# Layer 1's modulation matmuls as bf16 passes over halves made in place in two buffers

### Which function is being tuned?

```python
silu_c = jax.nn.silu(c)          # (1, 1024)
silu_cc = jax.nn.silu(c_ctx)     # (1024,)
for layer in range(DEPTH):       # DEPTH = 2
    m_l = split(silu_c @ ada_w[layer] + ada_b[layer], 6)    # ada_w: (2, 1024, 6144)
    m_c = split(silu_cc @ ada_w[layer] + ada_b[layer], 6)
    h = rmsnorm(x) * (1 + m[1]) + m[0]
    x = x + m[2] * (three_mixers(h @ w_in[layer]) @ w_out[layer])
    h2 = rmsnorm(x) * (1 + m[4]) + m[3]
    # layer 0: dense SwiGLU, (silu(h2 @ w1) * (h2 @ w3)) @ w2, width 2816
    # layer 1: two of eight experts of that form for each latent token
    x = x + m[5] * channel_mixer(h2)
```

### Which lines change?

- Layer 1's pieces are no longer multiplied in f32. The upper 16 bits of each f32 word are read in place as a bf16 high half (stride of two), and VectorE writes the low half, raw minus high, over the lower 16 bits of the same words (`dve_ada_halve`, one instruction of 128x4096 for each piece).
- The silu'd vectors are split once into four bf16 columns, high and low (`SCP`); TensorE multiplies them with both halves, 16 bf16 matmuls a piece in place of 8 in f32. The selection matrices that spread the results now add a high and a low row.
- The pieces go by turns through R1 and a second buffer, Z, and each is loaded one place earlier.
- VectorE makes the halves at chunk 1, behind the split of the next tile, or at chunk 2 where a tile has two pieces: piece 0 in tile 0, piece 1 in tile 1, 2 and 3 in tile 2, 4 in 3, 5 in 4, 6 in 5, 7 in 6, 8 and 9 in 7, 10 in 8, 11 in 9.
- A semaphore of the recurrent mixer is merged with another that counts behind it; its waits keep their meaning.

```diff
@@ constants
-            sel[32 * g + r, r] = 1
-            sel8[32 * g + r, 2 * g + r] = 1
+            sel[[32 * g + r, 32 * g + 2 + r], r] = 1
+            sel8[[32 * g + r, 32 * g + 2 + r], 2 * g + r] = 1
...
+        SCP = BYTES[:, 1024:1536].bitcast(BF16).rearrange("p (k c) -> p k c", c=32)
...
-                  "E2": A(24, KC, 512),
+                  "E2": A(24, KC, 512), "Z": A(0, KC, 512),
...
-        free = {6: ("norm_tp", KC)}
+        free = {6: ("norm_tp", KC), 8: ("out_mm", 2 * NT)}
...
-        FFN_LOADS += [(0 if j == 0 else 40 * j // 12, 1, ("ada", 1, j)) for j in range(12)]
+        FFN_LOADS += [(0 if j < 2 else 40 * (j - 1) // 12, 1, ("ada", 1, j)) for j in range(12)]
...
-                    place = {"w1": "R0", "w3": "R0", "ada": "R1", "w2": f"R{n % 2}"}[key[0]]
+                    place = {"w1": "R0", "w3": "R0", "ada": ("R1", "Z")[n % 2], "w2": f"R{n % 2}"}[key[0]]
...
+        def ada_halves(v):
+
+            v = v.rearrange("p k n -> p (k n)").bitcast(BF16).rearrange("p (k n two) -> p k n two", n=2048, two=2)
+            return v[:, :, :, 1], v[:, :, :, 0]
+
+        def dve_ada_halve(dve, j):
+
+            raw = raw_full(dve, ("ada", 1, j))
+            hi, lo = ada_halves(raw)
+            dve.tensor_tensor(lo, ada_view(raw), hi, ALU.subtract).then_inc(S("ada_halved"), 1)
+
+        def dve_silu_parts(dve):
+            dve.wait_ge(S("sc_ready"), 1)
+            dve.wait_ge(S("filled"), 3)
+            dve.tensor_copy(SCP[:, :, 0:2], SC[:, :, 0:2]).then_inc(S("filled"), 1)
+            dve.wait_ge(S("filled"), 4)
+            dve.tensor_tensor(SCP[:, :, 2:4], SC[:, :, 0:2], SCP[:, :, 0:2], ALU.subtract).then_inc(S("ada_halved"), 1)
...
-            w = ada_view(raw_full(pe, ("ada", L, j)))
             ps = B(ADA_ACC)
+            if L == 0:
+                parts_of, c = [ada_view(raw_full(pe, ("ada", L, j)))], SC
+            else:
+                pe.wait_ge(S("ada_halved"), j + 2)
+                parts_of, c = ada_halves(items["ada", L, j]["raw"]), SCP
...
             for n in range(2):
-                for g in range(4):
-                    mm = pe.matmul(ps[32 * g:32 * g + 32, :], SC[:, 2 * kk + n, :], w[:, n, 512 * g:512 * g + 512],
-                                   start=kk == 0 and n == 0, stop=kk == 3 and n == 1)
+                for w in parts_of:
+                    for g in range(4):
+                        mm = pe.matmul(ps[32 * g:32 * g + 32, :], c[:, 2 * kk + n, :], w[:, n, 512 * g:512 * g + 512],
+                                       start=kk == 0 and n == 0 and w is parts_of[0],
+                                       stop=kk == 3 and n == 1 and w is parts_of[-1])
...
+        HALVES_DUE = {("w1", 0): (0,)}
+        for j in range(1, 12):
+            HALVES_DUE.setdefault(SPLIT_ITEMS[(40 * (j + 1) // 12 - 2) // 4], []).append(j)
+
         def dve_ffn(dve):
...
                     if c == 1:
                         dve_split(dve, SPLIT_ITEMS[SPLIT_ITEMS.index(key) + 1])
+                        if HALVES_DUE.get(key, ())[:1]:
+                            dve_ada_halve(dve, HALVES_DUE[key][0])
+                    if c == 2 and HALVES_DUE.get(key, ())[1:]:
+                        dve_ada_halve(dve, HALVES_DUE[key][1])
```

More of the change, by code:

```diff
@@ L241, in trunk @@
             for d in range(2):
-                in_layer0.update({f"h{d}{p}_qp": 1, f"h{d}{p}_upd": 3 * len(LEVELS)})
+                in_layer0.update({f"h{d}{p}_upd": 1 + 3 * len(LEVELS)})
         for step in ("s", "mx", "nb", "exp", "r", "ratio", "p", "pt", "at", "pv", "o"):
@@ L253, in trunk @@
         RAW_AT = {"R0": A(129, KC, 512), "R1": A(145, KC, 512), "E0": A(40, KC, 512), "E1": A(72, KC, 512),
-                  "E2": A(24, KC, 512),
+                  "E2": A(24, KC, 512), "Z": A(0, KC, 512),
                   "H0": A(129, KC // 2, 512), "H1": A(137, KC // 2, 512)}
-        BLOCKS = {"R0": (0, 1), "R1": (2, 3), "E0": (4,), "E1": (5,), "E2": (6,), "H0": (0,), "H1": (1,)}
-        free = {6: ("norm_tp", KC)}
+        BLOCKS = {"R0": (0, 1), "R1": (2, 3), "E0": (4,), "E1": (5,), "E2": (6,), "Z": (8,), "H0": (0,), "H1": (1,)}
+        free = {6: ("norm_tp", KC), 8: ("out_mm", 2 * NT)}
         loads = {place: 0 for place in RAW_AT}
@@ L486, in pe_ada_spread @@
             else:
-                rows = slice(32 * g, 32 * g + 2)
+                rows = slice(32 * g, 32 * g + 4)
                 sel = K[rows, K_AT[K_SELT] + P * r:K_AT[K_SELT] + P * r + P]
@@ L882, in hgrn_queries @@
             eng.tensor_tensor(QP[d][:, PAIRS[p], a:], Q[:, PAIRS[p], a:], FG[d][:, PAIRS[p], a:],
-                              ALU.mult).then_inc(S(f"h{d}{p}_qp"), 1)
+                              ALU.mult).then_inc(S(f"h{d}{p}_upd"), 1)
         def hgrn_double(eng, L, d, p, n_level):
@@ L899, in hgrn_double @@
             eng.wait_ge(S(f"h{p}_mm"), since(L, f"h{p}_mm") + n_level + 2)
-            eng.wait_ge(S(n + "qp"), since(L, n + "qp") + 1)
-            if n_level:
-                eng.wait_ge(S(n + "upd"), since(L, n + "upd") + 3 * n_level)
+            eng.wait_ge(S(n + "upd"), since(L, n + "upd") + 1 + 3 * n_level)
             for g in range(2):
@@ L927, in act_cross_keys @@
                 if n_level:
-                    act.wait_ge(S(f"h{d}{p}_upd"), since(L, f"h{d}{p}_upd") + 3 * n_level)
+                    act.wait_ge(S(f"h{d}{p}_upd"), since(L, f"h{d}{p}_upd") + 1 + 3 * n_level)
                 def halves(v):
@@ L945, in pe_levels @@
                             n = f"h{d}{p}_"
[L946 to L949, removed]
+                            pe.wait_ge(S(n + "upd"), since(L, n + "upd") + 1 + 3 * n_level)
                         pe.wait_ge(S(f"h{p}_keys"), since(L, f"h{p}_keys") + 2 * n_level + 2)
@@ L1032, in dve_mix @@
             dve_norm_first(dve, L)
+            if L == 0:
+                dve_silu_parts(dve)
             dve_proj_first(dve, L)
@@ L1047, in pe_states @@
                 for d in range(2):
-                    pe.wait_ge(S(f"h{d}{p}_upd"), since(L, f"h{d}{p}_upd") + 3 * len(LEVELS))
+                    pe.wait_ge(S(f"h{d}{p}_upd"), since(L, f"h{d}{p}_upd") + 1 + 3 * len(LEVELS))
             for i in range(3):
@@ L2143, in dve_fill @@
             dve.memset(NEGH[:, :], -0.5).then_inc(S("filled"), 1)
+            dve.memset(SCP[:, :, :], 0.0).then_inc(S("filled"), 1)
             dve.wait_ge(S("rows_turned"), 1)
```

### What does the profiler show before the change?

One profiled execution on the slowest core, in us unless ns is written; L12 is line 12 of the kernel. 1 busy time (PEld: TensorE's weight loads), 2 busy tenths in 40 slices (PEclk: granted clock), 3 DMA queues, 4 the chain that ended last, 5 costly groups with the idle time before them and its releaser, 6 DMA issues.

```text
span 1838.2 us, 34033 instructions
## 1 busy us (share of the span) xinstructions
PE 1769.7 (96%) x14950; PEld 1114.3 (61%) x15001; DVE 1151.5 (63%) x1385; ACT 368.6 (20%) x671; POOL 82.9 (5%) x76
## 2 busy tenths in 40 slices
PE   6999999989999999999999978999999999999998
PEld 2434556674544444445465644878696878778695
DVE  1240176896433323214224696999999999999998
ACT  1101155242422222112013432201101010000000
POOL 0033000020000000000330001000000000000000
PEclk9999999999999999999999999999999999999999
DMA  9832200002445454230221017699999999999994
GB/s 371 309 138 69 92 1 29 18 24 98 174 188 206 183 206 160 94 113 3 89 92 69 1 47 281 255 417 409 418 416 415 418 412 419 413 418 410 412 416 194
DMA packets 98842, 408.72 MB, mean 222 GB/s; under 512 B 14008, under 2 KB 20856, under 8 KB 84368
## 3 DMA queue, kind: packets, MB, share of 16 engines
q1 hardware_dynamic: 96504, 405.54, 56.0%
q10 hardware_dynamic: 2200, 1.08, 0.2%
HBM read 405.55 MB, written 1.05 MB: 221 GB/s over the span
## 4 chain that ended last, share of the span: by engine, by line
PE 79%; DVE 10%; DMA 4%; issue 3%; ACT 2%; PEld 1%; ACTq 0%; PEldq 0%; DVEq 0%; SPq 0%; POOL 0%; POOLq 0%
PE PS L1548 12%; PE PS L1924 10%; PE PS L710 9%; PE PS L708 8%; PE PS L1506 6%; PE PS L1898 5%; PE PS L1900 5%; PE PS L1901 5%; DMA ARENA<-in_moe_w 3%; DVE ARENA L2020 2%; PE PS L454 2%; PE PS L1412 2%; PE PS L1274 2%; DVE ARENA L908 2%; DVE ARENA L905 1%
## 5 line engine op out<-in xcount | busy, mean ns | idle before, releaser
L2020 DVE TENSOR_TENSOR ARENA<-ARENA 128x2816 bf16<-128x2816 f32 (+2 forms) x184 | 567.3, 3122 | 23.1 <-DMA ARENA<-in_moe_w 22.6
L1898 PE MATMUL PS<-ARENA 128*128 128x96 bf16 x2816 | 378.6, 209 | 5.8 <-DVE ARENA L2020 3.0
L1900 PE MATMUL PS<-ARENA 128*128 128x96 bf16 x2816 | 378.4, 209 | 1.7 <-issue 1.7
L1901 PE MATMUL PS<-ARENA 128*128 128x96 bf16 x2816 | 378.3, 206 | 0.4 <-issue 0.2
L1900 PEld LDWEIGHTS PS<-ARENA 128*128 128x128 bf16 x2816 | 354.7, 126 | 8.8 <-issue 8.6
L1898 PEld LDWEIGHTS PS<-ARENA 128*128 128x128 bf16 x2816 | 346.3, 123 | 11.8 <-issue 7.5
L1901 PEld LDWEIGHTS PS<-ARENA 128*128 128x128 bf16 x2816 | 298.4, 106 | 2.5 <-issue 2.4
L710 PE MATMUL PS<-ARENA 128*128 128x512 f32 (+1 forms) x608 | 236.9, 530 | 1.3 <-DVE ARENA L623 1.3
L1924 PE MATMUL PS<-ARENA 128*96 128x512 bf16 x960 | 216.1, 384 | 0.4 <-DVE ARENA L2020 0.4
L1548 PE MATMUL PS<-ARENA 128*128 128x512 bf16 x960 | 213.5, 379 | 1.7 <-issue 0.6
L1924 PEld LDWEIGHTS PS<-ARENA 128*96 128x96 bf16 x960 | 116.2, 122 | 93.7 <-issue 0.8
(11 more groups left out here) (242 smaller groups left out, 1704.4 us busy)
## 6 DMA issues: line engine op xcount, KB each, us to landing
ARENA<-in_moe_w SPq DMA_DIRECT2D x128, 1408.0 KB, 13.9
ARENA<-in_moe_w SPq DMA_DIRECT2D x48, 1536.0 KB, 16.0
ARENA<-in_ada_w SPq DMA_DIRECT2D x24, 2048.0 KB, 10.1
ARENA<-in_ffn_w SPq DMA_DIRECT2D x15, 2048.0 KB, 7.8
ARENA<-in_w_in SPq DMA_DIRECT2D x11, 2048.0 KB, 7.9
ARENA<-in_moe_w SPq DMA_DIRECT2D x16, 1024.0 KB, 16.0
ARENA<-in_w_in SPq DMA_DIRECT2D x6, 1024.0 KB, 7.0
ARENA<-in_w_out SPq DMA_DIRECT2D x8, 512.0 KB, 4.5
```

Source lines behind the costliest of these rows:

```text
L1898: pe.matmul(out, hi[:, h][:, f], HEH[:, k, :], start=k == 0 and b % 4 == 0, stop=False, skip_group_check=True)
L1900: pe.matmul(out, hi[:, h][:, f], HEL[:, k, :], start=False, stop=False, skip_group_check=True)
L1901: mm = pe.matmul(out, lo[:, h][:, f], HEH[:, k, :], start=False, stop=k == KC - 1, skip_group_check=True)
L2020: dve.tensor_tensor(WLO[q % NSLOT][:, 0:n], RAW[q % NSLOT][:, 0:n], WHI[q % NSLOT][:, 0:n], ALU.subtract).then_inc(S("m_lo"), 1)
```

### How fast was the old version?

| | |
|---|---|
| time, median of 3 | 1840.94 us (1838.22 to 1841.01) |
| profiled execution: span | 1838.2 us |
| TensorE matmul busy | 1769.7 us (96%) |
| VectorE busy | 1151.5 us (63%) |
| ScalarE busy | 368.6 us (20%) |
| the SwiGLU of layer 0, its first 40 chunks | 465 to about 709 us of the span |
| modulation matmuls of layer 1 (L454) | 192 records, 23.1 us busy |
| granted TensorE clock | 0.9 or more of full speed in all 40 slices |

### Faster or slower?

The kernel now needs 1.3% more time.

The changed kernel takes 1865.62 us (median of 4 runs, 1864.27 to 1867.09), the kernel before 1840.95 us (1838.22 to 1841.01). The ratio is 1.0133, 95% interval 1.0119 to 1.0148: slower by 24.7 us. The profiled execution spans 1865.3 us, against 1838.2 us.

What follows compares the result with a forecast made beforehand. The prediction took TensorE to bound the kernel in layer 0's SwiGLU. From 1840.9 us it took off 11 us for cheaper matmuls and added 20.5 us for waits and semaphores: 1850.4 us, predicted as 1850 us, range 1843 to 1856.

Steps and rivals of the forecast that it cites:

- That TensorE bounds the stage: In layer 0's SwiGLU, chunks and modulation pieces stand end to end on TensorE, so a piece's matmuls or waits move the end.
- The five late halvings: Halvings of pieces 0, 1, 2, 7, 8 end too late: TensorE waits 5.2, 4.5, 3.6, 3.6, 3.2 us, about 20 us.
- the margin of at least 0.8 us: The other seven pieces are halved on VectorE at least 0.8 us before TensorE needs them.
- the price of a halving: Each of twelve halvings on VectorE takes 4.42 us, as the split of the same shape does.
- The saving of the bf16 passes: On TensorE a piece falls from 1.92 to about 0.95 us if strips still overlap; twelve pieces give back 11 us.
- That a wait costs its own length: In layer 0's SwiGLU, TensorE's five waits add about 20 us and half a microsecond of semaphores, with bf16 matmuls at 0.22 us.
- The loads, now one piece ahead: Loading pieces one place earlier costs nothing, as TensorE did not wait for loads.
- Splitting the silu'd vectors: Splitting these vectors adds under 0.5 us at the start.
- The forecast other side: A halving runs twice as fast as the split (2.2 us), five waits shrink by 11 us, ending at 1839.5 us; faster 0.07.

### Why the prediction missed the time

**The main cause.** In the changed kernel VectorE halves five of the twelve pieces only behind the 4.4 us split of the next weight tile, and TensorE, which bounds this stage, stands for 21.9 us in five waits; after each its clock is at 1.2 GHz for a few microseconds, which costs 12.2 us more. The cheaper matmuls give 9 to 10 us back. Sum: 21.9 (trace) + 12.2 - 9.5 (both from runs told below) = 24.6 us, of 24.7 us measured. With the five halvings moved ahead of the split, and nothing else changed, the kernel took 1831.0 us, 9.5 us less than before the change.

**That TensorE bounds the stage, so that waits there move the end: held.** VectorE's last product of the stage (at 729.28 us before, at 755.35 us after) comes 26.1 us later, and the span is 27.1 us longer. 1.5 of the 26.1 us are there before the stage begins; 1.4 of them are a dip of the clock that one execution has and another has not (last section). The stage itself grew by 24.6 us; by the trace alone it is 21.9 us of waits and 12.7 us of slow matmuls, less 9.8 us saved.

**The five late halvings, which pieces and how long: held.** Read from where the splits end and where TensorE wants the piece, the waits were to be 5.2, 4.5, 3.6, 3.6 and 3.2 us, 20.5 us with semaphores; they were 5.4, 4.6, 4.0, 4.1 and 3.8 us, 21.9 us. The other seven pieces held up no matmul, but the margin of at least 0.8 us forecast for them did not hold: the halving of piece 6 ended at 619.4 us, 0.1 us ahead of its first matmul (619.54). What was short in both is the price of a halving, taken as the split's 4.42 us: its mean is 5.03 us and its median 5.07 us. The groups of the kernel after by line and shape have the means (records, busy us, mean ns):

```profile
L388 DVE TENSOR_TENSOR ARENA<-ARENA 128x4096 bf16<-128x4096 f32 x15 | 66.3, 4422 | 63.0 <-ACT ARENA L382 63.0
L453 DVE TENSOR_TENSOR ARENA<-ARENA 128x4096 bf16<-128x4096 f32 x12 | 60.1, 5025 | 0.0
```

**The saving of the bf16 passes: right in kind, 11 us forecast.** A piece was to go from 1.92 to 0.95 us; twelve times that difference is 11.6 us, not 11. The four strips do overlap: 16 matmuls of 0.22 us in 1.03 us on the chain. By chain times a piece went from 1.85 to 1.03 us, twelve make 9.8 us, and the kernel with the five halvings moved ahead, which has no waits, won 9.5 us.

**That a wait costs its own length: this step failed.** The sum counted 20.5 us for the waits and priced every matmul behind them at 0.22 us, the full-clock figure. It has no term for the clock, and this missing term, 12.2 us, is most of the 15.2 us between the sum, 1850.4 us, and 1865.6 us; the rest is 1.4 us of longer waits, 1.5 us of smaller saving and 0.1 us that is not told apart. Filling the waits with throw-away matmuls, which leaves them as long as they are, brought the kernel from 1865.6 to 1853.5 us, and the granted clock behind the first wait from 0.50 to 1.00. With the pieces multiplied in f32 and the waits kept, the kernel took 1874.4 us, 33.8 us above the kernel before: 21.6 us of waits, and 12.2 us again. The hint was in the program, which runs such matmuls in several places where TensorE would stand (L468 before).

The Trainium skill, "TensorE: Matmul & The Clock Gate", section "What's actually happening", says that the array's clock passes a gate that lets half of the pulses through when the engine has been idle (1.2 GHz) and all when it has been busy (2.4 GHz). The trace agrees: 0.50 right behind the 5.4 us wait, 1.00 from 498 us on. The Trainium skill, same page, section "Wait — 56ns, not 53.3ns?", gives matmuls of 512 columns a start-to-start time of 426.7 ns at the lower level. The trace agrees there too: behind piece 0, the weight loads of the chunk matmuls stand 0.43 us apart, and 0.22 us once the clock is back.

**The loads, now one piece ahead, cost nothing: held.** In the whole stage the only waits of TensorE that the trace puts down to a releaser are the five for a halving, and none of them is for a transfer.

**Splitting the silu'd vectors, under 0.5 us at the start, not in the sum: held.** It cost nothing that shows: the same group of matmuls starts at 389.76 us before and at 389.71 us after.

**The forecast other side**, a halving twice as fast as the split, did not come: at the median it is 15% slower (5.07 against 4.42 us).

### What carries over to other kernels?

A new instruction on an engine with much idle time is free only if its place in that engine's order ends before the consumer wants it: look up, for each instance, where the instruction ahead of it ends, add the new duration, and compare with the start of the consumer. Where the consumer is TensorE, a wait of four or five microseconds is to be priced at about one and a half times its length here (34 us for 22 us of waits; 1.4 to 1.9 times for single ones), since what follows runs at half clock for a while. To tell the two costs apart, fill the wait with matmuls whose results are overwritten; to remove both, move the producer.

### What did the runs show of the hardware?

- A halving (f32 minus its own strided upper half, written over its lower half) takes 5.07 us at the median and the split of the same shape, with packed bf16 operands, 4.42 us in every instance. Two of the twelve in the changed kernel took 4.68 us, both while TensorE stood idle. Transfers alone do not make it long: at 4.68 us the DMA share was 0.71 (piece 0). With that wait filled by throw-away matmuls the same halving took 5.03 us at a DMA share of 0.75, and moved ahead of the split, with TensorE busy throughout, ScalarE for 4.0 us of it, and the DMA share at 0.03, it took 5.07 us. But the halving of piece 7 took 5.02 us although TensorE was busy for only 1.0 us of it. So TensorE's work bears on it; what exactly sets it is open.
- How slow TensorE is behind a wait depends on more than the wait's length: behind waits of 4.0 and 4.1 us the excess was 1.7 us each, behind 4.6 us 2.6 us, behind 3.8 us 3.3 us. In the kernel with the pieces in f32, piece 0 came behind the same wait of 5.4 us, and the excess was 1.4 us instead of 3.4 us. The excess is half of the time that TensorE works at a granted clock of 0.50: about 7.0 us of work behind piece 0's wait, 5.3 behind piece 1's, 3.4 behind those of pieces 2 and 7, 6.8 behind piece 8's (read from windows of the changed kernel).
- The clock need not fall during the wait. In the changed kernel it fell about 2 us into piece 0's wait (1.00 from 485 to 487 us, 0.51 from 487 to 488), but for pieces 2, 7 and 8 it was still 1.00 when the wait ended and fell within the first microsecond of work behind it (piece 8: 1.00 from 670.8 to 671.3 us, 0.52 from 671.3 to 672.0).
- The clock can fall in the same place in one execution and not in another. Some 390 us into the span, long before the changed stage, 16 f32 matmuls took 3.44 us in the changed kernel and 3.40 us in the one with filled waits (granted clock 0.57 from 391 to 395 us in both), but 2.05 us in the one with the halvings moved ahead and the one with the pieces in f32 (1.00), which have the same instructions up to there. That is 1.4 us of the 27.1 us between the two profiled spans; in how many of the other executions it stands is not known.
